# Second half of the down projection tile by tile, each tile's final norm behind its own matmuls

### What does this kernel compute?

```python
def _finish(x, oa, ob, gate_a, gate_b, w_pa, w_pb, w_o, norm2_g, w_gu, w_down):
    B, S, _ = x.shape
    m = gate_a * (oa.reshape(B, S, Q_A_WIDTH) @ w_pa) + gate_b * (ob.reshape(B, S, OUT_B_WIDTH) @ w_pb)
    x = x + m @ w_o
    gu = _rmsnorm(x, norm2_g) @ w_gu
    return x + (jax.nn.silu(gu[..., :D_FF]) * gu[..., D_FF:]) @ w_down
...
def _prompt_layer(x, ...):
    qa, ka, va, qb, kb, vb, gate_a, gate_b = _project(x, pos, norm1_g, w_in)
    oa, _ = _banded_attention(qa, ka, va, sinks.reshape(N_KV_A, GROUP_A))
...
    y = _finish(x, oa, ob, gate_a, gate_b, w_pa, w_pb, w_o, norm2_g, w_gu, w_down)
...
    y_prompt = _rmsnorm(xp, final_norm_g)
```

### Which lines change?

In every group, half n = 0 still goes weight tile by weight tile. Half n = 1 now goes token tile by token tile: for each j its three weight tiles one after the other, then the final norm of tile j. Before, only the last group (s = 1, g = 3) did so; in the others the norms stood behind the first branch projection of the next group, or behind the whole phase for the last group of sequence 0. The sample scores of group (1, 1) and the sample values of group (1, 2), which were spread over both halves, now all stand in the first half, two per weight tile (three behind the last for the values).

```diff
--- before.py
+++ after.py
@@ -442,8 +442,6 @@
                 if last and oc % 4 == 3:
                     self.add("s_pa", 1.8, i=oc // 4, n=n, bank=self.ring8())
                     self.add("s_pb", 0.45, i=oc // 4, bank=self.ring8())
-                if oc == 0 and g:
-                    self.final_norm(s, g - 1)
                 if oc == 3 and g:
                     for j in range(4):
                         self.add("xt", G=G, s=s, g=g, j=j)
@@ -508,33 +506,31 @@
                 m = self.slot(s, g, "dn%d" % (3 * n + part))
                 self.add("s_dn", (1.8, 1.8, 1.4)[part], n=n, part=part, m=m, bank=bank)
 
-            for n in range(1 if last else 2):
-                for part in range(3):
-                    for j in range(4):
-                        dn(n, part, j)
-                        if (s, g, n, part, j) == (0, 3, 0, 0, 3):
-                            for t in range(4):
-                                self.add("trig", s=1, t=t)
-                        if (s, g) == (1, 1) and j == 3:
-                            self.sample_scores(3 + 3 * n + part)
-                        if (s, g) == (1, 2) and (j == 3 or (n, part, j) == (1, 1, 1)):
-
-                            self.sample_values(banks[4 - 4 * n + self.sv % 4])
-                    if last:
-                        sample_dn(n, part, banks[7])
+            for part in range(3):
+                for j in range(4):
+                    dn(0, part, j)
+                    if (s, g, part, j) == (0, 3, 0, 3):
+                        for t in range(4):
+                            self.add("trig", s=1, t=t)
+                    if (s, g) == (1, 1) and j % 2:
+                        self.sample_scores(3 + 2 * part + j // 2)
+                    if (s, g) == (1, 2):
+
+                        for _ in range(2 if (part, j) == (2, 3) else j % 2):
+                            self.sample_values(banks[4 + self.sv % 4])
+                if last:
+                    sample_dn(0, part, banks[7])
+
             if last:
-
                 for part in range(3):
                     sample_dn(1, part, banks[0])
-                for j in range(4):
-                    for part in range(3):
-                        dn(1, part, j)
-                    self.final_norm(s, 3, (j,))
-                    if j == 0:
-                        self.nid += 1
-                        self.add("s_final", nid=self.nid - 1)
-        if s == 0:
-            self.final_norm(s, 3)
+            for j in range(4):
+                for part in range(3):
+                    dn(1, part, j)
+                self.final_norm(s, g, (j,))
+                if last and j == 0:
+                    self.nid += 1
+                    self.add("s_final", nid=self.nid - 1)
 
 
     def sample_load(self, b):
```

### What did one profiled run look like?

How to read it: one execution, slowest core, us unless ns; L and a number is a source line. 1 busy time by engine, 2 the same in 40 slices (tenths; PEclk the granted TensorE clock), 3 DMA queues, 4 the chain that set the end, 5 groups by cost and what they waited for, 6 DMA issues and landing times.

```text
span 2488.9 us, 37517 instructions; the slowest of 8 cores (2463.4 to 2488.9 us)
## 1 busy us (share of the span) xinstructions
PE 2248.6 (90%) x12258; PEld 1151.6 (46%) x12496; DVE 1036.4 (42%) x1464; ACT 1040.2 (42%) x1818; POOL 434.2 (17%) x329
## 2 busy tenths in 40 slices
PE   3896888899999999989989998879999998999897
PEld 1564545444444444444446654544444443444343
DVE  4555665423133143142144775543214566414322
ACT  4553479944235135125135548993213212322211
POOL 2353432110010010020054542211001002001000
PEclk9998999999999999999999999999999998999999
DMA  7778863247567576565755769124557788885342
GB/s 210 106 114 117 125 99 61 68 144 242 181 220 236 181 230 240 178 254 186 186 156 149 169 172 170 52 94 172 197 183 251 221 254 258 243 254 196 138 149 82
DMA packets 95178, 431.62 MB, mean 173 GB/s; under 512 B 11538, under 2 KB 47234, under 8 KB 68034
## 3 DMA queue, kind: packets, MB, share of 16 engines
q1 hardware_dynamic: 86338, 371.47, 47.9%
q0 software_dynamic: 8656, 57.74, 13.9%
HBM read 441.54 MB, written 144.79 MB: 236 GB/s over the span
## 4 chain that ended last, share of the span: by engine, by line
PE 75%; DMA 7%; issue 6%; DVE 6%; ACT 5%; SPq 1%; POOL 1%; DVEq 0%; ACTq 0%; POOLq 0%
PE pbank L1069 23%; PE pbank L1083 11%; PE pbank L874 9%; PE pbank L1017 8%; PE pbank L1029 4%; PE pbank L1053 4%; PE pbank L901 3%; DMA arena<-wb_b 2%; DMA pb<-arena 2%; PE pbank L941 2%; ACT arena L1327 2%; DVE arena L1565 1%; PE pbank L1097 1%; PE pbank L985 1%; PE pbank L883 1%
## 5 line engine op out<-in xcount | busy, mean ns | idle before, releaser
L1069 PE MATMUL pbank<-arena 128*128 128x512 bf16 x2754 | 616.3, 382 | 15.8 <-DVE arena L1495 10.8
L1069 PEld LDWEIGHTS pbank<-arena 128*128 128x128 bf16 x2816 | 274.6, 98 | 345.0 <-issue 27.3
L874 PE MATMUL pbank<-arena 128*128 128x512 bf16 x1307 | 321.5, 388 | 24.8 <-DVE arena L1495 18.5
L1083 PE MATMUL pbank<-arena 128*128 128x512 bf16 x1376 | 305.9, 380 | 7.6 <-DMA arena<-wb_b 4.9
L1591 DVE TENSOR_TENSOR arena<-pbank,arena 128x512 bf16<-128x512 f32 x176 | 121.5, 691 | 431.8 <-PE pbank L1069 379.5
L1908 POOL TENSOR_TENSOR arena<-arena 128x512 bf16<-128x512 f32 x64 | 82.5, 1293 | 1162.6 <-DVE arena L1575 1162.6
L1232 ACT ACTIVATE arena<-arena 128x1024 bf16<-128x1024 f32 (+1 forms) x99 | 104.0, 1051 | 390.8 <-DVE arena L1600 279.7
L1343 ACT ACTIVATE arena<-pbank 128x512 f32<-128x512 f32 x176 | 105.0, 597 | 364.4 <-PE pbank L1069 362.9
L1302 ACT ACTIVATE arena<-pbank 128x512 bf16<-128x512 f32 (+1 forms) x400 | 235.6, 594 | 34.5 <-PE pbank L951 29.1
L1017 PE MATMUL pbank<-arena 128*128 128x512 bf16 x1005 | 230.3, 379 | 2.8 <-DVE arena L1575 1.7
L1083 PEld LDWEIGHTS pbank<-arena 128*128 128x128 bf16 x1408 | 137.1, 98 | 171.8 <-issue 9.3
(11 more groups left out here) (147 smaller groups left out, 2740.9 us busy)
## 6 DMA issues: line engine op xcount, KB each, us to landing
arena<-wb_b SPq DMA_DIRECT2D x184, 1024.0 KB, 6.7
arena<-xp SPq DMA_DIRECT2D x64, 512.0 KB, 10.1
sb<-cb SPq DMA_DIRECT2D x32, 1022.0 KB, 10.7
wb_b<-wb POOLq DMA_DIRECT2D x23, 1024.0 KB, 14.0
yp<-arena POOLq DMA_DIRECT2D x32, 512.0 KB, 3.5
arena<-wb_b SPq DMA_DIRECT2D x16, 768.0 KB, 5.3
arena<-cb SPq DMA_DIRECT2D x96, 128.0 KB, 5.4
arena<-wa POOLq DMA_DIRECT2D x10, 1024.0 KB, 13.0
```

Of the source, the lines that this page charges most:

```text
L874: mm = pe.matmul(PB(it["bank"]), w[:, c8, it["c0"]:it["c0"] + 128], hT[:, c8, t * 512:(t + 1) * 512], start=(c8 == 0), stop=(c8 == 7))
L1069: mm = pe.matmul(PB(bank), w[:, c8, c0 + (fc % 2) * 128:c0 + (fc % 2 + 1) * 128], h2T[:, c8, :], start=(c8 == 0), stop=(c8 == 7))
L1083: mm = pe.matmul(PB(it["bank"]), aT[:, 8 * part + f, j * 128:(j + 1) * 128], w[:, f, :], start=(part == 0 and f == 0), stop=(part == 2 and ...
```

### What were the times without the change?

| | |
|---|---|
| time, median of 3 runs | 2488.31 us (2484.72 to 2491.58) |
| profiled execution | 2490.38 us, span 2488.9 us, cores 2463.4 to 2488.9 |
| PE (TensorE) busy | 2248.6 us, 90% of the span |
| DVE (VectorE) busy | 1036.4 us, 42% |
| ACT (ScalarE) busy | 1040.2 us, 42% |
| POOL (GpSimd) busy | 434.2 us, 17% |
| chain that ended last | PE 75%, DMA 7%, issue 6%, DVE 6%, ACT 5% |
| down projection, L1083 | 1376 matmuls recorded, 305.9 us busy, 7.6 us idle before them |

### What happened to the run time?

Change in run time: +0.76%.

The changed kernel takes 2504.36 us (median) against 2486.51 us for the kernel before on the same chip. The ratio of the two is 1.0076 (95% interval 1.0054 to 1.0099), so it is slower by about 19 us. Each median is over six executions, of which one was in a slower state of the chip, and the ratio leaves those out.

What follows compares the result with a forecast made beforehand. The prediction took TensorE as the bound where the change acts, so only waiting could move; its terms -5 + 5 + 6, with sample work even, gave +6 us, 2494 us, range 2478 to 2508.

Steps and rivals of the forecast that it cites:

- with tile 3 alone behind the last matmul its store goes out about 3 us earlier, with less queued around it: -5 us: Boundary between the sequences: the last store of sequence 0 leaves earlier, shortening TensorE's 8.2 us wait for the copy; -5 us.
- a weight tile behind the cosine and sine loads is wanted 5.3 us sooner: +5 us: Group 3 of sequence 0: second half's second weight tile, already late, is wanted after 8 matmuls instead of 32; +5 us.
- a wait of 1 us on each of six seams: +6 us: Seams to the next group: a buffer freed later leaves 7.4 us against a 6.8 us median landing; +6 us.
- sample work: even: Scores and values packed into the first half: possible VectorE relief against held weight loads and TensorE waits, counted as even.
- the relief at the seam: One seam: packing sample work into the first half may shorten the 11.7 us that VectorE costs there.
- its best case: Strongest other side: seam loads land inside 7.4 us, packed scores free VectorE; +5, -8 and -8 give 2477 us.

### Why the prediction held, and which of its steps did not

The prediction said 2494 us, slower by 6, from three terms: 5 us won at the boundary between the sequences, 5 lost there to a late weight tile, 6 lost at six seams between groups, and the sample work even. The measured time, 2504.36 us, lies in its range (2478 to 2508) and on the side of its sum. It had held a change within 0.3% a little more likely than a slower kernel (0.42 against 0.38). Two of its steps were wrong, two more were too large, and the loss is three times the sum.

**Main cause.** The 18 to 19 us have two large parts (group (s, g) is group g of sequence s). One is the sample work packed into the first half of the down projections of groups (1, 1) and (1, 2): with the whole change in those two groups alone the kernel took 1.0036 times the time before (+9 us), and with the packing alone, in the old order of matmuls, 1.0030 (+7 us). The other is the boundary between the sequences, where the stretch from the last down projection of sequence 0 to the first of sequence 1 grew from 626.3 to 633.6 us (mean of eight cores). With both undone and the new order kept in the four other groups, the ratio is 1.0007 (0.9986 to 1.0028); with the sample groups alone undone, and so the new order at the boundary, it is 1.0059 (1.0041 to 1.0076), which puts the boundary at 8.1 us in the mean over the cores.

**Step "with tile 3 alone behind the last matmul its store goes out about 3 us earlier, with less queued around it: -5 us": wrong in sign.** TensorE's wait for the copy behind the stores grew from 6.9 to 12.7 us in the mean of the cores, +5.8 in place of -5. In the boundary stretch about +4 us are left for this step (7.8 us in all, less the 3.6 of the step below). The store did go out earlier (on core 2 3.1 us, counted from the start of the down projection). More was queued around it, not less. The plan asks for weight tiles by the order of use, and two loads for sequence 1, which wait for the buffers of the down projection's weights, stand ahead of the stores in GpSimd's queue, which issued them in order. In tile order those buffers are free only in the last tile, so the stores of tiles 0 to 2 were held until 1238.28 us, and the last one left with three stores and two loads (512 and 1024 KB) in flight. How long the four stores took to land on core 2 (min/median/max), in the kernel before, the changed kernel, and with the two loads moved behind the stores:

```profile
DMA to landing us min/median/max: 5.2/7.1/8.0
```

```profile
DMA to landing us min/median/max: 14.6/16.6/18.8
```

```profile
DMA to landing us min/median/max: 2.9/3.8/4.6
```

In the changed kernel the DMA engines were busy nearly without a break from 1238 to 1260 us, all of it with GpSimd's own queue (packets, MB, share of 16 engines):

```profile
q0 software_dynamic: 963, 4.06, 100.3%
```

With the two loads moved they were busy for 51% of the time while the stores went out (1210 to 1228). Over all cores the median landing of a store is 6.0, 14.0 and 3.5 us in the three kernels.

With the two loads behind the stores the boundary stretch fell to 624.2 us, TensorE's wait for the copy to 3.9 us, and the kernel took 1.0042 times the time before instead of 1.0076. So a gain of 3 us in that wait was there to be had from the new order (6.9 to 3.9), and the order of the GpSimd queue turned it into a loss. With all three loads behind the stores nothing was won (1.0079): TensorE then waited 15.0 to 17.5 us for the first.

**Step "a weight tile behind the cosine and sine loads is wanted 5.3 us sooner: +5 us": right in kind, a little too large.** From the first to the last matmul of that down projection the four kernels with the new order took 42.3 us in the mean (42.2, 43.8, 39.5, 43.6), the five with the old one 38.7 (39.6, 39.4, 38.6, 38.3, 37.8): +3.6 us. The 39.5 is the kernel that also held back the first load of sequence 1; without it the difference is 4.5 us.

**Step "a wait of 1 us on each of six seams: +6 us": too large.** The buffer is freed late as argued (42 of the half's 88 matmuls later than in the old order, not two thirds of the half), but the load mostly lands in time: TensorE's wait for it at the four ordinary seams is 0.2 to 0.5 us in the mean of the cores. Over the three seams of sequence 0 the new order costs 537.0 us in the mean of six kernels against 534.9 of three, +2.1 us, nearly all at the first, and +0.2 at the one behind group (1, 0), against 4 forecast for these four. In time, with only the four ordinary groups in the new order, it is +1.7 us of 2488 (+3.6 in the mean over the cores).

**Step "sample work: even": wrong, and the largest miss.** It weighed the relief at the seam against waits at the loads and the values, but gave the waits no size, and the relief one (8 us) only for its best case. Group (1, 2): seven sample steps that were spread over 38 us now stand in 19 us. Each needs a cast on ScalarE of cached values that were just loaded into one of two buffers, and the loads didn't keep that pace. ScalarE's waits for them on core 2 from 2195 to 2250 us (total, times, longest), before and changed:

```profile
ACT arena L1376 <- DMA arena<-cb: 26.3, 8, 6.9
```

```profile
ACT arena L1372 <- DMA arena<-cb: 34.2, 11, 6.4
```

TensorE waits for the cast 7.0 us in the mean of eight cores against 3.2 before, and for a bank that VectorE still holds 1.5 us more; from its down projection to the next one the group takes 5.9 us longer (226.5 us in the mean of the five kernels that have the whole change there, 220.6 in the three with neither). Packing alone shows the same 5 us, so the order of the matmuls has no part in it. Group (1, 1): SyncE's queue on core 2 of the changed kernel, from the first half on:

```profile
2019.77 0.38 SPq L1947 DMA_DIRECT2D arena<-wb_b  x1
2020.25 0.52 SPq L1935 DMA_DIRECT2D sb<-cb  x1
2026.09 0.34 SPq L2039 DMA_DIRECT2D arena<-ca  x1
2026.48 1.55 SPq L2039 DMA_DIRECT2D arena<-cb  x3
2028.08 1.10 SPq L2043 DMA_DIRECT2D arena<-s_qd  x2
2030.54 0.33 SPq L2039 DMA_DIRECT2D arena<-ca  x1
2030.92 1.38 SPq L2039 DMA_DIRECT2D arena<-cb  x3
2032.34 0.91 SPq L2043 DMA_DIRECT2D arena<-s_qd  x2
2033.34 0.38 SPq L1947 DMA_DIRECT2D arena<-wb_b  x1
```

The sixth weight tile (2033.34) stands behind two sets of sample keys, each of which waits until VectorE has done with the keys in its buffer (the queue's waits for it there are 15.4 us in 5 times). TensorE had used up the other tiles at 2034.5 and waited 6.7 us for it, 9.6 us in the mean of the cores. In the old order that tile is wanted behind 64 matmuls of the half and not behind 16, 10 us later at 0.216 us each. Behind it, the old wait of 8.5 us for VectorE at the seam is mostly gone, so about 6 us of loss stay (210.0 us in the mean of the same five kernels, 207.1 in the changed one, and 204.4 in the three). So the relief that the prediction hoped for did come, and the wait for the tile took more than it gave.

The forecast is thus right by its range, and by the direction of the sum: one term of the wrong sign, two too large and one left at zero came out at a third of the loss. That the time fell inside the range, 4 us from its end, is in part luck: its terms add up to 6 us, and the only other case that it works out is one of a gain (2477 us, just below its range).

**Open.** The parts measured one by one add up to 21.4 us (seams 2.1, boundary 7.8, sample groups 11.5), and the whole measured 18 to 19. The stretch of the sample groups is 433 to 435 us in three kernels and 440 to 441 in two others with the same plan for it. Both of the latter ran on one chip, and at least two of the former on another, so the chip may be the reason, or what the variants did ahead; no kernel was profiled on both. The same difference hides the gain of the kernel with the boundary alone undone: its boundary stretch is 6.4 us shorter than in the changed kernel, and its sample groups take 7.7 us longer. Sample values in tile order but spread over both halves were not tried either: a load of values would then stand behind a weight load that waits for the last tile, and that tile behind the values.

### What carries over to other kernels?

When matmuls are reordered so that operands are held longer, ask what else stands in the queue that waits for those buffers: here the loads barely came late for TensorE at the ordinary seams, but the stores that stood behind such loads did, and key loads pushed a weight load back. In this kernel a DMA that waited for a semaphore (21.3 us in GpSimd's queue) held the stores behind it, so put what is ready first ahead of it. Work packed beside a stage has to fit the pace of its own loads, not only the idle time of the engines. And where a forecast is a sum of small terms, a term set to zero for lack of a size deserves a width of its own.

### What did the runs show of the hardware that was not expected?

In this kernel a long wait of TensorE cost more than its length, as the granted clock was low behind it. Around the 6.7 us wait in (1, 1) of the changed kernel (core 2: us, PE busy (x), PEclk, DMA share, GB/s):

```profile
2034.00:2041.00 7.00, 0.49 (x3) 0.69 0.75 237
2041.00:2045.00 4.00, 3.77 (x9) 0.50 0.74 225
2045.00:2049.00 4.00, 4.00 (x16) 0.77 0.66 172
2049.00:2053.00 4.00, 4.00 (x20) 1.00 0.88 269
```

When the matmuls resume at 2041, the granted clock is 0.50 (1.2 GHz), and 25 of them are recorded in 8 us where 20 fit in 4 us at full clock. In the mean of the cores the down projection of that group grew by 11.9 us (37.7 to 49.6), while the waits in it are 9.6 us. The Trainium skill, "TensorE: Matmul & The Clock Gate", section "What's actually happening", ties the granted clock to how busy the array has been of late; these four rows agree with it.
